# Input projections placed among the attention steps, and banded steps that span both key heads

**Trace summary.** One profiled execution on the slowest core, in us unless ns is written; L12 is line 12 of the kernel. 1 busy time (PEld: TensorE's weight loads), 2 busy tenths in 40 slices (PEclk: granted clock), 3 DMA queues, 4 the chain that ended last, 5 costly groups with the idle time before them and its releaser, 6 DMA issues.

```text
span 1940.7 us, 28977 instructions
## 1 busy us (share of the span) xinstructions
PE 1858.4 (96%) x11809; PEld 1677.2 (86%) x11809; DVE 894.2 (46%) x1675; ACT 550.1 (28%) x1200; POOL 182.7 (9%) x365
## 2 busy tenths in 40 slices
PE   5999999989989789999999999999999999999998
PEld 5999998876666589998879999888889999998887
DVE  4754533564556542523341454444444444444445
ACT  4500004664554421402540231111111111111112
POOL 2422111001211400110000000000000000000001
PEclk9999997876887899999999999999999999999999
DMA  8634224014430350444524111111101111111102
GB/s 287 203 93 169 92 70 145 24 58 139 130 108 9 120 176 23 164 147 157 213 92 174 44 44 44 44 44 43 36 32 40 43 43 43 43 43 43 54 0 98
DMA packets 110601, 173.51 MB, mean 89 GB/s; under 512 B 7416, under 2 KB 78584, under 8 KB 110488
## 3 DMA queue, kind: packets, MB, share of 16 engines
q1 hardware_dynamic: 101960, 148.80, 22.9%
q0 software_dynamic: 8544, 23.34, 3.5%
HBM read 140.27 MB, written 32.77 MB: 89 GB/s over the span
## 4 chain that ended last, share of the span: by engine, by line
PE 87%; DVE 3%; DMA 3%; ACT 2%; issue 2%; POOL 2%; SPq 0%; DVEq 0%; ACTq 0%; POOLq 0%
PE banks L1656 26%; PE banks L1632 22%; PE banks L1968 21%; PE banks L1727 2%; PE banks L1847 2%; PE banks L1757 2%; PE banks L1820 2%; PE banks L1770 2%; PE banks L1839 2%; PE banks L1769 1%; PE banks L1620 1%; DMA w_raw<-in_cache_mem_k 1%; PE banks L1867 1%; PE banks L1782 1%; ACT attn L1050 1%
## 5 line engine op out<-in xcount | busy, mean ns | idle before, releaser
L1632 PE MATMUL banks<-w_hi,xt_hi 128*128 128x256 f32 x1352 | 382.7, 283 | 9.5 <-DVE w_lo L1214 6.6
L1632 PE MATMUL banks<-w_lo,xt_hi 128*128 128x256 f32 x1352 | 379.4, 281 | 0.0
L1632 PE MATMUL banks<-w_hi,xt_lo 128*128 128x256 f32 x1352 | 379.3, 281 | 0.0
L1656 PE MATMUL banks<-xt_hi,w_hi 128*128 128x384 f32 x960 | 323.5, 337 | 0.0
L1656 PE MATMUL banks<-xt_hi,w_lo 128*128 128x384 f32 x960 | 323.1, 337 | 0.0
L1656 PE MATMUL banks<-xt_lo,w_hi 128*128 128x384 f32 x960 | 322.9, 336 | 0.0
L905 ACT ACTIVATE w_hi<-w_raw 128x2048 fp32r<-128x2048 f32 x61 | 116.8, 1915 | 614.3 <-PE banks L1632 285.4
L1632 PEld LDWEIGHTS banks<-w_hi,xt_hi 128*128 128x128 f32 x1352 | 256.2, 190 | 10.7 <-DVE w_lo L1214 7.2
L1632 PEld LDWEIGHTS banks<-w_lo,xt_hi 128*128 128x128 f32 x1352 | 256.1, 189 | 0.0
L1632 PEld LDWEIGHTS banks<-w_hi,xt_lo 128*128 128x128 f32 x1352 | 256.0, 189 | 0.0
L1560 DVE TENSOR_TENSOR h<-h,banks 128x512 f32<-128x512 f32 x288 | 192.2, 685 | 108.2 <-PE banks L1968 106.6
(11 more groups left out here) (191 smaller groups left out, 2249.0 us busy)
## 6 DMA issues: line engine op xcount, KB each, us to landing
w_raw<-in_w_up SPq DMA_DIRECT2D x16, 1024.0 KB, 5.5
w_raw<-in_w_down SPq DMA_DIRECT2D x16, 1024.0 KB, 4.8
w_raw<-in_w_in SPq DMA_DIRECT2D x9, 1024.0 KB, 5.3
w_raw<-in_w_xkv SPq DMA_DIRECT2D x8, 1024.0 KB, 7.8
attn<-in_cache_diff_k SPq DMA_DIRECT2D x8, 1024.0 KB, 5.5
attn<-in_cache_diff_v SPq DMA_DIRECT2D x8, 1024.0 KB, 5.3
w_raw<-in_cache_mem_k SPq DMA_DIRECT2D x16, 512.0 KB, 8.0
scaled<-mix_d SPq DMA_DIRECT2D x9, 512.0 KB, 4.0
```

The source lines that it names most:

```text
L1632: last = mm(ps[q % 4][:, 0:UC], xt[:, k, tok:tok + P], w[:, k, :], start=(k == 0 and n == 0), stop=(k == KD - 1 and n == 2))
L1656: last = mm(out, w[:, k, :], xt[:, k, tok:tok + CH], start=(k == 0 and n == 0), stop=(k == KD - 1 and n == 2))
```

**Timings so far.**

- runs: 1943.68, 1949.25, 1980.02 us (median 1949.25)
- the profiled execution: its own time: 1942.47 us
- the profiled execution: its span: 1940.7 us
- TensorE matmul busy: 1858.4 us (96%)
- TensorE weight load busy: 1677.2 us (86%)
- VectorE busy: 894.2 us (46%)
- ScalarE busy: 550.1 us (28%)
- GpSimd busy: 182.7 us (9%)
- TensorE's share of the chain that ended last: 87%
- mean granted clock of TensorE: 0.953

**Task.**

```python
qa, ka, va, qb, kb, vb = project(rmsnorm(hp, g_attn), w_in, pos_p)       # one projection, 1024 -> 2304, rotary
oa = swa_prompt(qa, ka, va, sinks)      # band: 8 query heads on 2 key heads, a frame reads its own chunk and 2 before
ob = rmsnorm(diff_prompt(qb, kb, vb, lam), g_subln) * (1 - lam_init)     # 4 heads, two softmaxes each, all chunks before
hp = hp + concat([oa, ob]) @ w_out
mk, mv = mem_kv(mem_prompt, g_mem, w_xkv)                                # 256 memory rows, 1024 -> 2048
hp = hp + cross_attn(rmsnorm(hp, g_cross), mk, mv, w_xq, w_xo)
hp = hp + square(relu(rmsnorm(hp, g_mlp) @ w_up)) @ w_down
# the same for the 8 streams, whose attentions read cached keys and values (128 banded rows, 512 full rows,
# 256 memory rows each); outputs are y and the new keys and values
```

**Patch.** The streams' banded steps come first. 36 + 5 projection steps (w_in units in a new order) run before the attentions; 40 go two by two into the iterations 0 to 19, behind the transposes of the probabilities; the 16 of the memory go one by one into chosen iterations of the full attention, ahead of those transposes. A banded step is now a tile and half of the query heads of both key heads. Memory rows are normalised and transposed inside the full attention. Weights have two split buffers where they had three, the streams' cached keys and values one each where they had two, and several tensors move. Residual rows are loaded 3 + 6 tiles where it was 6 + 3.

```diff
-SWA = [("swa", t, kv) for t in range(PT) for kv in range(2)]
 SWAS = [("swas", b, 0) for b in range(DECB)]
+SWA = [("swa", t, j) for t in range(PT) for j in range(2)]
...
-STEPS = SWA + SWAS + MIXED_DIFF + MIXED
+STEPS = SWAS + SWA + MIXED_DIFF + MIXED
...
+UNIT_ORDER = [7, 2, 0, 1, 3, 5, 4, 6, 8]
+Q_BESIDE, Q_KV, Q_OUT = 4 * TT, 9 * TT, 9 * TT + 8 * MT
+BESIDE = {i: () for i in range(-1, I_X)}
+BESIDE[-1] = tuple(range(Q_BESIDE, Q_BESIDE + 5))
+for _i in range(20):
+    BESIDE[_i] = (Q_BESIDE + 5 + 2 * _i, Q_BESIDE + 6 + 2 * _i)
+_kv_beside = [7, 10, 11, 12, 13, 14, 15, 18, 21, 22, 23, 25, 26, 29, 30, 31]
+for _n, _i in enumerate(_kv_beside):
+    BESIDE[I_DIFF + _i] = (Q_KV + _n,)
...
+        def bank_of(q):
+
+            if q < Q_BESIDE:
+                return ps[q % 4][:, 0:UC], q - 3
+            if q < Q_KV:
+                return ps[2 + q % 2][:, 0:UC], q - 1
+            if q < Q_OUT:
+                return ps[7][:, 0:UC], q
+            return ps[q % 4][:, 0:UC], q - 3
...
             if kind == "swa":
-                return 2 * (i % 2) + j
+                return j
             if kind == "swas":
-                return 2 * (i % 2)
+                return i % 2
...
+            sp.wait_ge(s_gemm, Q_OUT)
+            for t in range(3):
                 sp.dma_start(h[:, t, :], x_tile(t)).then_inc(s_h, 16)
...
+            for t in range(3, TT):
+                sp.dma_start(h[:, t, :], x_tile(t)).then_inc(s_h_mid if t < 6 else s_h_late, 16)
...
+                    for q in BESIDE.get(i, ()):
+                        finish_beside(q)
...
+            turn(0)
+            pe.wait_ge(s_wlo, 1)
+            for t in range(TT):
+                if t + 1 < TT:
+                    turn(t + 1)
+                pe.wait_ge(s_xt, 2 * (t + 1))
+                project(Q_IN + t, 0, xt_hi, xt_lo, t * P)
+            for q in range(Q_IN + TT, Q_BESIDE):
+                project_beside(q)
...
+                if kind == "swa":
+                    first = max(x - 1, 0)
+                    for v in range(2):
+                        before = scores_before(i, v)
+                        if before is not None:
+                            pe.wait_ge(s_exp, before)
+                    for g in range(2):
+                        for v in range(2):
+                            rows = slice(64 * v, 64 * v + 64)
+                            last = mm(score_parts(i, v)[:, g, P * (first - x + 1):NMEM], qt_swa[rows, x % 2, 2 * y + g, :],
+                                      kt_swa[rows, first * P:(x + 1) * P], start=True, stop=True)
+                            if g == 1:
+                                last.then_inc(s_sc, 1)
+                    return
...
             def attention(before, first, end):
+                for q in BESIDE.get(before, ()):
+                    project_beside(q)
...
+                    for q in beside[:1]:
+                        if q >= Q_KV:
+                            project_beside(q)
                     if first <= i - 1 < end:
                         turn_probs(i - 1)
-
+                    for q in beside:
+                        if q < Q_KV:
+                            project_beside(q)
```

More of the change, by code:

```diff
@@ L87 @@
 PREP = {i: [] for i in range(-2, I_END)}
[L88 to L103, removed]
+PREP[-1] += [(("q_swa", PT), 0), (("k_swa", 0), 1), (("k_swa", 1), 7), (("k_swa", 2), 4),
+             (("kc_swa", 0), 5), (("kc_swa", 1), 6)]
+for _t in range(PT):
+    PREP[I_SWA + 2 * _t - 2].append((("q_swa", _t), 7))
+for _h in range(4):
+    for _g in range(4):
+        PREP[STEP_NO[("diff", _h, 0)] - (5 if _h else 4) + _g].append((("head", 4 * _h + _g), 7))
+PREP[I_DIFF] += [(("q8", 0), 7), (("k8", 0), 7)]
+PREP[STEP_NO[DIFFS[0]]] += [(("mem", _g), 7) for _g in range(4)]
+for _b in range(DECB):
+    for _g in range(4):
+        PREP[STEP_NO[DIFFS[_b]] - 2 + _g // 2].append((("kc_diff", 4 * _b + _g), 7))
 PREP[I_LAST + 5].append((("mix8", 0), 7))
@@ L112 @@
 PREP_NO = {what: n for n, (_, what, _) in enumerate(PREP_LIST)}
+UNIT_ORDER = [7, 2, 0, 1, 3, 5, 4, 6, 8]
[7 more added lines that the diff above has]
+    BESIDE[I_DIFF + _i] = (Q_KV + _n,)
+I_KV_DONE = I_DIFF + _kv_beside[-1] + 1
+assert sorted(q for qs in BESIDE.values() for q in qs) == list(range(Q_BESIDE, Q_OUT))
 def prep_before_on_bank(n):
@@ L139, in region @@
                 else:
-                    out.append([ctx.enter_context(g) for g in guards])
+                    out.append([whole(ctx.enter_context(g)) for g in guards])
             return out
@@ new lines, in build @@
+        with ExitStack() as attn:
+            stage = passing(attn, "stage", [P, 4, UC])
+            ostage = passing(attn, "ostage", [P, 4, 256])
+            with ExitStack() as early:
+                x_in = passing(early, "x_in", [P, 4, D])
+            probs = passing(attn, "probs", [P, 2, 2048])
+            turned = passing(attn, "turned", [P, 2, 1024])
+            with ExitStack() as band:
+                rope_tab = passing(band, "rope_tab", [P, TT * 96])
+                rope_a = passing(band, "rope_a", [P, 2, UC])
+                rope_b = passing(band, "rope_b", [P, 2, UC])
+                q_raw = passing(band, "q_raw", [P, 2, 512])
+                qt_swa = passing(band, "qt_swa", [P, 2, 4, P])
+                with ExitStack() as keys:
+                    k_raw_swa = passing(keys, "k_raw_swa", [P, TT, P])
+                ktc_swa = passing(band, "ktc_swa", [P, DECB, P])
+                between = passing(band, "between", [P, TT * P - DECB * P])
+                v_swa = passing(band, "v_swa", [P, TT, P])
+                kt_swa = passing(band, "kt_swa", [P, TOK])
+                vn_swa = passing(band, "vn_swa", [P, DECB, P])
+                zs = passing(band, "zs", [P, DECB, P])
+            with ExitStack() as full:
+                xm_hi = passing(full, "xm_hi", [P, KD, NMEM], F32R)
+                xm_lo = passing(full, "xm_lo", [P, KD, NMEM], F32R)
+                heads_g = passing(full, "heads_g", [P, 5, SEQ], F32R)
@@ L200, in build @@
             [("sq", [P, 2, GF, CH], F32), ("hid_hi", [P, 2, GF, CH], F32R), ("hid_lo", [P, 2, GF, CH], F32R)])
[L201 to L207, removed]
+        (v_x, kt_x, v_x2), (h,) = region(
@@ L225, in build @@
[L225 to L244, removed]
@@ L247, in build @@
[L247 to L250, removed]
+        ktc_diff = [ktc_b[:, p] for p in range(2)]
+        q8, k8 = kc_diff[:, 0, :], kc_diff[:, 1, :]
+        memx = vc_diff[:, :, :].rearrange("p (m a) n -> p m (a n)", m=MT)
+        memsc = ktc_b[:, 1].rearrange("p (m a) n -> p m (a n)", m=MT)
@@ L251, in build @@
+        gain_mem = mix8[:, :]
+        head_q, head_k = head_raw[:, 0], head_raw[:, 1]
+        head_v = [hv_b[:, p] for p in range(2)]
+        head_set = [heads_b, heads_g]
+        q_head = [[t[:, c, :] for c in range(2)] for t in head_set]
+        k_head = [[t[:, 2 + c, :] for c in range(2)] for t in head_set]
+        k_head_lo = [t[:, 4, :] for t in head_set]
         mix_t = gain[:, 0:512].rearrange("p (k t) -> p k t", k=4)
@@ L400, in build @@
+        def last_step(u):
+            return first_step(u + 1) - 1
+        UNIT_AT = {first_step(u): u for u in range(U_OUT)}
+        def bank_of(q):
[6 more added lines that the diff above has]
+            return ps[q % 4][:, 0:UC], q - 3
         x_prompt, x_sample = a["x_prompt"][0], a["x_sample"].rearrange("b s d -> (b s) d")
@@ L558, in _ @@
+            load_tile(0, x_tile(0))
+            load_gain("g_attn")
             sp.dma_start(ident[:, :], a["c_ident"]).then_inc(s_ident, 16)
+            load_tile(1, x_tile(1))
             load_unit(0)
-            load_tile(F_MEM + 1, a["mem_prompt"][0, P:2 * P, :])
+            for t in range(2, 4):
+                load_tile(t, x_tile(t))
+            sp.dma_start(rope_tab[:, :], a["c_rope"]).then_inc(s_const, 16)
+            load_tile(4, x_tile(4))
             load_unit(1)
-            sp.dma_start(rope_tab[:, :], a["c_rope"]).then_inc(s_const, 16)
@@ L605, in load_stream_values @@
-            def load_stream_values(b):
-                sp.wait_ge(s_av, I_DIFF if b < 2 else STEP_NO[DIFFS[b - 2]] + 1)
-                sp.dma_start(vc_diff[b % 2], a["cache_diff_v"][0, b].rearrange("(t p) h d -> p t (h d)", p=P))\
-                    .then_inc(s_vd[b % 2], 16)
-                sp.dma_start(vn_diff[b % 2][0:DECS], dv_s[b * DECS:(b + 1) * DECS, :]).then_inc(s_vd[b % 2], 16)
+            for t in range(5, TT):
+                load_tile(t, x_tile(t))
+            load_constants()
@@ new lines, in _, with load_band_queries, wait_stored @@
+            for u in range(2, 5):
+                load_unit(u)
+            def load_band_queries(n):
+                if n >= 2:
+                    sp.wait_ge(s_prep, PREP_NO[("q_swa", PT if n == 2 else n - 3)] + 1)
+                t = PT if n == 0 else n - 1
+                sp.dma_start(q_raw[:, n % 2, :], q_swa_d[t * P:(t + 1) * P, :]).then_inc(s_q_in[n % 2], 16)
```

(172 more changed lines are left out.)

404 lines of the change are left out of this document (206 added, 198 removed).

**Effect.** The kernel now needs 3.4% more time.

The kernel got slower: 2013.4 us median of ten runs (2002.72 to 2017.71) against 1952.54 us before in ten runs of the same series (1932.4 to 1983.95). The ratio is 1.034, with a 95% interval of 1.0303 to 1.0377; slow runs of the kernel before are left out of it, which is why it is above the ratio of the medians.

What follows compares the result with a forecast made beforehand. TensorE was taken to bound the kernel, busy 1858.4 of 1940.7 us. Gains of 47 (band) and 35 (full attention) less 8 (start) and 5 (residual loads) net 69: 1942 - 69 = 1873, forecast 1875 us, range 1836 to 1912.

Steps and rivals of the forecast that it cites:

- which independent matmuls can fill: Both attentions: TensorE's idle time, 9 and 27 us, is mostly short waits inside the softmax chain, fillable by independent matmuls.
- 240 + 45 us would become 250: Full attention: with one memory projection in 16 of its 40 steps, 285 us in series becomes 250, 35 won.
- 109 us at most: Both attentions: 261 of 370 us is busy time weighted by the clock, so at most 109 us can be won.
- 242 to 195 us, 47 won: Banded attention: 130 + 112 us in series falls to about 195, each step getting 5.6 us of dense work.
- the prediction's own weighting: Attentions: TensorE busy time times granted clock, 121.13 x 0.76 = 92 us and 213.43 x 0.79 = 169 us.
- the strongest way to a slower end: Attentions: VectorE serves projections in order with softmax, the 109 us stay lost, time 1967 us; chance of slower 0.04.
- The start was to lose 8 us: Start: it loses the memory projections that covered normalisation, 8 us lost; 18.9 us already idle in the first 50.
- Later residual loads were to cost 5 us: Ahead of the output projection: later residual loads lose 5 us.

**Why the prediction was wrong.**

The forecast was 1875 us, a gain of 69 us; the kernel took 2013.4 us, by the ratio 3.4% more than before.

**The main cause.** The 16 projections of the memory's keys and values filled none of the idle time of the full attention and brought more of it. With them the attention took 364.1 us and TensorE was idle for 70.7 of these; with them and their loads, splits and stores moved out into a dense block behind it, and nothing else changed, it took 279.6 us, 39.9 of them idle, and the block 47.9. So they cost 84.5 us inside and 47.9 outside, and the kernel went from 2013.4 to 1978.93 us. With the projections inside but each cut to 3 of its 24 matmuls, the idle time was still 70.2 us. So it is not the matmuls that bring it but what comes with them.

**The step that failed.** The prediction said that the idle time of TensorE consists of short waits "which independent matmuls can fill", and from that, that 240 + 45 us would become 250. The projections are not independent, and three things show in the traces.

- Their bank is the one that the preparing transposes use: 12.0 us of idle time stood directly ahead of projections, and 6.7 of it is put down to evacuations of those transposes by ScalarE or VectorE.
- Their weights are loaded by the queue that loads the cached keys, in order: for keys issued behind two weight units TensorE stood 8.40 us, and all waits for cached keys and new values (14.2 + 2.6 us) were gone with the projections moved out.
- Their evacuation and the splitting of their weights are work for VectorE and ScalarE (26 and 18 us more in the loop with them than without), and TensorE's waits for the output stage of VectorE were 14.7 us with them and 7.3 without.

These are readings of traces; no run changed the bank, the queue or the splitting alone. Nor was there always idle time to fill: the iteration of head 1, tile 0, to take one, ran at full clock and took 4.7 us without a projection and 7.3 with one.

The Trainium skill, page PSUM — Partial Sum Buffer, section PSUM bank collisions raise a hardware error, says that two engines cannot access the same bank in the same partitions in the same cycle, which would make such turns a must wherever a bank is shared in that way; no run here tries it.

**The clock.** The prediction read 109 us at most as winnable from idle time and low clock. In the banded attention, with 5.6 us of dense work in nearly every iteration, the clock did rise, from 0.78 to 0.95. In the full attention it stayed at 0.78, so the projections ran there at the price of the loop: 58.65 us for 384 matmuls that cost 44.8 in a dense stretch. One projection in each of 16 among 40 iterations left the mean clock where it was.

**The banded attention.** The forecast was 242 to 195 us, 47 won; measured were 238.2 to 229.9, 8.3 won. By the prediction's own weighting, 47 was out of reach: of the 130 us before the change 92 were full-speed work, which leaves 38. Of the mechanism one half was right, as the low clock went; the other was not, as idle time was not filled but rose from 8.9 to 31.6 us. The largest wait there in the changed kernel:

```profile
PE banks L1996 <- DVE gain L1503: 13.3, 7, 4.0
```

These are the values of the streams' banded steps, waiting for VectorE to copy out the step before (line 1503). In the order of VectorE that copy stands behind the rotation of the iteration's second projection. This is the strongest way to a slower end that the prediction named, VectorE doing both in order; it is read from the trace and was not tried by a run. The prediction priced that end at 1967 us, with 25 us for start and loads where its own sum has 8 and 5. The measured time lies 46 us beyond it, since it let the moved projections cost their full time and no more, and since it had no term for an attention that grows by itself: without the projections inside, the full attention still took 279.6 us where it had taken 245.8.

**The smaller terms.** The start was to lose 8 us and lost 12.7; its largest new wait, 9.3 us, is one in which the split of a weight unit on ScalarE waited for a load. (The idle time that the prediction read in the first 50 us of before is 50 - 29.93 = 20.1 us, not 18.9.) Later residual loads were to cost 5 us, and the output projection did take 8.4 us longer. But its idle time was spent on the loads of the attention's outputs, 13.3 us in two waits where one of 3.0 us had been before. The longer one, 9.9 us, is for loads that were issued 4.3 us behind the end of the attention and ahead of the residual loads; before the change they were issued 10.8 us ahead of that end. So the residual loads are not what that wait was for. The rest of the kernel gained 13.4 us, 12.6 of it busy time of the same matmuls (clock 1.00 against 0.99); nothing forecast it and why is not known.

**What else made the full attention longer.** Cached keys and values loaded once instead of eight times: 19.4 us less, about the waits for those loads. Their transposes spread over more iterations instead of bunched in two: 13.5 us less on top. With the projections out, both together gave 17.8 us, though no load of keys was waited for any more. The attention then still took 16.0 us more than before the change. In that trace 20.2 us of idle time stand ahead of the preparing transposes, where it was 3.8 before: the change moved more of them into the full attention (the memory rows, the first stream's keys), all on one bank. That is read and not tried by a run, so the 16.0 us stay open. Putting the projections behind the transposes of the probabilities and not ahead gave 7.0 us: their place within the iteration is not the main cause.

With loads, transposes and projections all taken out of it, the kernel took 1963.75 us, against about 1932 before in the same series. So the rest of the change gained nothing either: start and banded attention took 391.3 us together, 388.9 in series before.

So, of 118.3 us that the full attention grew: 84.5 with the projections, 17.8 with the loads and bunched transposes once the projections are out, 16.0 open. Taken out in the other order, the loads and transposes are worth 32.9 us and the projections 69.4; the waits for keys go with either.

**What to carry to other kernels.**

Idle time in an in-order engine is a place only for work that does not wait for what the idle time is made of. Before moving matmuls beside a latency chain, list the bank they write, the queue that brings their operands and the engines that prepare and evacuate them, and see whether the chain uses the same: here all three were shared, and 16 projections added 31 us of idle time. Price moved work by the clock of where it goes, not of where it comes from, and check iteration by iteration that it lands where the engine waits. A gain that is forecast for one stage must not be larger than the idle time and low clock of that stage. The load queue of this kernel is in order too: a load that waits for a buffer holds up every load behind it, as with the keys whose buffer was free at 517.3 us and which were issued at 531.9.

**What the runs showed of the hardware.**

In one passage a wait of about two microseconds was followed by some ten at the low clock, with the engine busy throughout. In the run with loads left out, transposes spread and projections moved out, three iterations of the full attention in a row:

```profile
519.00:528.40 9.40, 7.16 (x42) 4.93 (x40) 5.37 (x11) 5.25 (x12) 1.54 (x4) 0.96 0.02 7
528.40:538.60 10.20, 10.20 (x60) 5.15 (x59) 6.49 (x12) 3.72 (x7) 0.61 (x1) 0.54 0.21 62
538.60:549.00 10.40, 10.05 (x83) 8.23 (x83) 4.96 (x16) 6.04 (x20) 2.47 (x7) 1.00 0.32 85
```

The columns are the stretch, TensorE's busy time, then the other engines', and behind them the granted clock and the share and rate of the DMA engines. The first iteration has one wait of 2.24 us and the clock at 0.96; the second has no idle time and the clock at 0.54, mostly its lower level; the third is back at 1.00. But waits of 1.88 and 1.59 us in the two iterations ahead of these were followed by a clock of 1.00, so whether the wait brought the low clock is not shown. The loop with projections of 3 matmuls had the idle time of that with full ones, 70 us, with less work, and a lower clock, 0.71 against 0.78.
